# Expert weights in pages by kind, two pages of down weights, and tables of chosen tokens per quad

## The chip, the cores and the metric

The kernel runs on one core of a Trainium2 chip, all in f32. The metric is the device time of one execution in microseconds (us); the median of several executions is compared.

## The reference, cut to what matters

Two layers of an encoder on 256 tokens of width 1024. Each layer has four token mixers (short convolution, S5, latent attention, Hyena), gates that merge them, cross attention, and last a mixture of 32 experts, of which each token takes two out of one group. Only the last part is rebuilt by the change:

```python
g_idx = jnp.argmax(g_logits, axis=-1)
top_v, top_i = lax.top_k(e_logits, TOP_K)          # in the chosen group of 8
e_w = jax.nn.softmax(top_v, axis=-1) * g_w
combine = jnp.sum(jax.nn.one_hot(expert_id, N_EXPERTS) * e_w[..., None], axis=1)
for g in range(N_GROUPS):
    hid = silu(einsum('td,edf->tef', t, w_gate[sl])) * einsum('td,edf->tef', t, w_up[sl])
    out = out + einsum('tef,efd->td', hid * combine[:, sl, None], w_down[sl])
```

The weights of one expert are 1024x256 for gate and up and 256x1024 for down, 1 MiB each; a layer's experts are 96 MiB, all of which are read.

## The kernel before

**Expert stage.** The 32 experts go in 8 quads of 4 (`QUADS`, `QUAD`), and each expert has 32 slots for tokens (`SLOTS`); a path for crowded experts (`with pe.Else()`) exists and a flag skips it. VectorE makes `pick`, a 0/1 table of tokens against slots for all 32 experts, and `wpick`, the same times the weights; TensorE transposes `wpick` into `back` (`turn_slots`) during quad 0. Per quad q TensorE then does, in this order: the gate and up products (`gate_up`, L2093), the gather of quad q+1's tokens into `hg` (`gather`, L2083), the transposes of the hidden values (`turn_values`, L2100), the scatter of quad q-1 (`scatter`, L2118), and the down product (`come_down`, L2111). In the products the four experts of a quad take four strips of 32 columns of the array, so matmuls come in rounds of four. ScalarE makes silu and copies out of PSUM (L935, L943, L952, L957); VectorE multiplies gate and up (`expert_value`, L1577) and copies the second half of the down rows (L1591). After quad 7's scatter VectorE adds to `xT` (L1619).

**Pages.** `gates` (4 MiB) takes the low half of the contracted rows of gate and up of a quad, `wide` (4 MiB) the high half: a low page and a high page, in pieces of 4 KB per expert, kind and partition. The first layer has one page for down weights (four ring slots, `first_page`), the second layer two (`other_page`: ring slots 4 and 5, `memT`, `both_dft`). In this text a load of 4 MiB is called a low, high or down page.

**Order of the loads.** SyncE issues every weight load in an order written out by hand and waits for semaphores between them. Quad 0's pages go out during cross attention. After that, per quad q: low page when the low product of quad q-1 is done, high page when its high product is, then a down page when the down product that used its place is done. The next layer's ring loads stand behind the last of these.

**S5.** `s5_b_blocks` and `s5_c_blocks` build the second layer's S5 matrices in `gates`. In the first layer's quad 7 VectorE does this after the low product of quad 7 and before that quad's hidden values. The raw parameters, 1 MiB in pieces of 64 and 256 bytes, come into ring slot 4 between cross attention and the experts. `memT` holds the normed memory for both layers, `both_dft` the transform tables.

## Time and profile before

| | |
|---|---|
| median of 3 runs | 1513.23 us (1512.5 to 1514.71) |
| the profiled execution | 1512.9 us, of it 1511.0 us span |
| TensorE matmul busy | 1348.3 us (89%) |
| VectorE busy | 747.3 us (49%) |
| ScalarE busy | 467.9 us (31%) |
| HBM read | 325.75 MB, 216 GB/s over the span |

Times in the rows are counted from the span's start. PE is TensorE's matmuls, DVE VectorE, ACT ScalarE, POOL GpSimd, and SPq the queue on which SyncE issues transfers. A name such as psum<-hT,ring is what was written and read. "Idle before" with a name is who ended it. Several instructions of a row (x32) run one behind the other or, in strips, side by side; an f32 matmul stands as two.

### The profile page before, as it was taken

The page shows a single profiled execution, that of the slowest core. Times are in us where ns is not written, and L with a number is a line of the kernel's source. Part 1 is how long each engine was busy: PE and PEld are TensorE (multiplying, and loading weights), DVE is VectorE, ACT ScalarE, POOL GpSimd, SP SyncE. Part 2 cuts the span into 40 slices and gives each one's busy share as a digit, 9 for nine tenths or more (in the row PEclk, how much of TensorE's full clock was granted, in tenths as well). Part 3 has the DMA queues.
Part 4 walks back from the last instruction along what each step waited for, and adds up shares of the span by engine and source line. Part 5 has one row for each costly group of instructions (what it writes and reads, how often), then busy time and mean ns, then how long its engine had stood idle before and what let it go on. Part 6 is the DMA issues. An engine that isn't in the chain of part 4 may idle for free.

```text
span 1511.0 us, 19261 instructions
## 1 busy us (share of the span) xinstructions
PE 1348.3 (89%) x7867; PEld 1008.3 (67%) x7867; DVE 747.3 (49%) x1404; ACT 467.9 (31%) x932; POOL 26.1 (2%) x50
## 2 busy tenths in 40 slices
PE   7999999999999977776689999999999998766677
PEld 6778888867889743332268888888678887432344
DVE  6787987569831420200228968774896324000002
ACT  3633666352102310200035336762620022100011
POOL 5000000000000000000010000000000000000000
PEclk9999999999999988988899999999999999988899
DMA  9544444522374469999955454544205934999995
GB/s 239 163 119 140 129 129 133 147 97 71 112 263 182 140 270 414 412 413 414 409 153 164 119 144 135 137 133 138 102 30 165 334 108 173 400 413 413 414 406 208
DMA packets 191648, 328.12 MB, mean 217 GB/s; under 512 B 48810, under 2 KB 135416, under 8 KB 184387
## 3 DMA queue, kind: packets, MB, share of 16 engines
q1 hardware_dynamic: 189442, 324.68, 61.3%
q0 software_dynamic: 1536, 1.57, 0.5%
q8 instruction: 66, 1.08, 0.3%
q10 hardware_dynamic: 576, 0.57, 0.1%
q14 instruction: 28, 0.22, 0.0%
HBM read 325.75 MB, written 1.05 MB: 216 GB/s over the span
## 4 chain that ended last, share of the span: by engine, by line
PE 66%; DMA 21%; DVE 9%; ACT 2%; issue 2%; SPq 1%; DVEq 0%; ACTq 0%
PE psum L1677 42%; DMA wide<-in_moe_w_up 20%; PE psum L2093 6%; PE psum L1744 2%; PE psum L2037 2%; PE psum L1904 1%; PE psum L2118 1%; PE psum L1767 1%; PE psum L1731 1%; PE psum L1971 1%; PE psum L2083 1%; PE psum L1939 1%; PE psum L2111 1%; PE psum L1778 1%; DVE arena L1275 1%
## 5 line engine op out<-in xcount | busy, mean ns | idle before, releaser
L1677 PE MATMUL psum<-hT,ring 128*128 128x256 f32 x2464 | 542.2, 380 | 1.3 <-DVE hT L1149 1.3
L1677 PEld LDWEIGHTS psum<-hT,ring 128*128 128x128 f32 x2464 | 463.4, 189 | 76.6 <-issue 13.3
L2093 PE MATMUL psum<-wide,arena 128*32 128x512 f32 x512 | 85.3, 828 | 75.3 <-DMA wide<-in_moe_w_up 75.3
L1577 DVE TENSOR_TENSOR arena<-arena,psum 128x256 f32<-128x256 f32 x16 | 9.7, 609 | 239.8 <-ACT arena L943 239.8
L2093 PEld LDWEIGHTS psum<-wide,arena 128*32 128x32 f32 x512 | 19.6, 146 | 140.9 <-DMA wide<-in_moe_w_up 88.4
L1677 PE MATMUL psum<-wide,ring 128*128 128x256 f32 x512 | 113.2, 380 | 0.0
L662 ACT ACTIVATE arena<-psum 128x512 f32<-128x512 f32 (+2 forms) x76 | 41.2, 553 | 212.9 <-PE psum L1677 165.5
L2093 PE MATMUL psum<-gates,arena 128*32 128x512 f32 x512 | 70.0, 696 | 41.0 <-DMA gates<-in_moe_w_up 39.6
L1677 PEld LDWEIGHTS psum<-wide,ring 128*128 128x128 f32 x512 | 96.5, 190 | 14.2 <-issue 1.6
L1591 DVE COPY rope_t<-psum 128x512 f32<-128x512 f32 x16 | 11.1, 692 | 154.0 <-PE psum L2111 154.0
L943 ACT ACTIVATE arena<-psum 128x256 f32<-128x256 f32 x16 | 6.1, 383 | 252.6 <-PE psum L2093 252.6
L1275 DVE TENSOR_TENSOR_SCAN arena<-s_col,arena 128x256 f32<-128x256 f32 x128 | 81.1, 675 | 0.1
L2093 PEld LDWEIGHTS psum<-gates,arena 128*32 128x32 f32 x512 | 20.4, 124 | 88.4 <-issue 86.5
L2083 PEld LDWEIGHTS psum<-arena 128*128 128x128 f32 x512 | 61.6, 201 | 12.3 <-issue 12.3
L2083 PE MATMUL psum<-arena 128*128 128x128 f32 x512 | 64.4, 287 | 2.0 <-DVE arena L1549 2.0
L2118 PE MATMUL psum<-arena,rope_t 128*128 128x256 f32 x256 | 58.0, 380 | 1.8 <-DVE rope_t L1591 1.8
L2111 PE MATMUL psum<-ring,arena 128*32 128x512 f32 x448 | 58.2, 595 | 1.5 <-ACT arena L952 1.5
L662 ACT ACT_TABLE_LOAD x46 | 59.0, 1283 | 1.4 <-PE psum L1767 0.6
L1258 DVE TENSOR_TENSOR arena<-psum,arena 128x512 f32<-128x512 f32 x64 | 44.1, 689 | 27.8 <-PE psum L1731 14.1
L1677 PE MATMUL psum<-arena,ring 128*128 128x256 f32 x256 | 56.4, 380 | 0.0
L1677 PEld LDWEIGHTS psum<-arena,ring 128*128 128x128 f32 x256 | 48.5, 190 | 8.1 <-issue 1.7
L2118 PEld LDWEIGHTS psum<-arena,rope_t 128*128 128x128 f32 x256 | 47.4, 190 | 9.4 <-ACT rope_t L957 3.6
(362 smaller groups left out, 1755.5 us busy)
## 6 DMA issues: line engine op xcount, KB each, us to landing
ring<-in_w_in SPq DMA_DIRECT2D x64, 1024.0 KB, 6.0
ring<-in_moe_w_down SPq DMA_DIRECT2D x50, 1024.0 KB, 17.8
gates<-in_moe_w_gate SPq DMA_DIRECT2D x16, 2048.0 KB, 19.8
gates<-in_moe_w_up SPq DMA_DIRECT2D x16, 2048.0 KB, 24.5
wide<-in_moe_w_gate SPq DMA_DIRECT2D x16, 2048.0 KB, 19.3
wide<-in_moe_w_up SPq DMA_DIRECT2D x16, 2048.0 KB, 23.5
ring<-in_s_w_glu SPq DMA_DIRECT2D x8, 1024.0 KB, 5.0
ring<-in_w_mix_out SPq DMA_DIRECT2D x8, 1024.0 KB, 5.3
```

What stands on the lines that cost most here:

```text
L662: sc.activation(dst, src, func, **kw).then_inc(*sig.rise())
L1258: step(v.tensor_tensor(prod[:, 0], bu, cos, ALU.mult))
L1275: step(v.tensor_tensor_scan(prod[:, 1, ri], decays, prod[:, 0, ri], 0.0, ALU.mult, ALU.add))
L1677: ins = pe.matmul(out, w[:, k, c0:c0 + m], rhs[:, k, :], start=k == 0, stop=k == nk - 1)
L1731: ins = pe.matmul(psum[:, q, ri * T:(ri + 1) * T], bT[rows, ri * 2 * WT + d * WT + j, :], (u_fwd, u_bwd)[d][rows, j, :], start=True, stop= ...
L1744: ins = pe.matmul(psum[rows, 4, 0:T], cT[:, ri * 2 * WT + d * WT + j, rows], of[q][:, ri, :], start=n == 0, stop=n == 3)
L1767: ins = pe.matmul(b[:, q * T:(q + 1) * T], qT[0:rows, h, q * P:(q + 1) * P], kT[0:rows, h, :], start=True, stop=True)
L2037: ins = pe.matmul(b[:, h * XD:(h + 1) * XD], memT[:, k, t * P:(t + 1) * P], w[:, k, XD:], start=k == 0, stop=k == KT - 1)
L2083: ins = pe.matmul(psum[:, 2 + k // 4, (k % 4) * P:(k % 4 + 1) * P], h_tok[:, t, k, :], pick[:, t, QUAD * q:QUAD * (q + 1), :].rearrange("p ...
L2093: ins = pe.matmul(psum[rows, b, :].rearrange("p (a c) -> p a c", a=2), hg[:, h * (KT // 2) + k, rows], gu_page[page][:, e, :, k, :], start ...
L2111: ins = pe.matmul(psum[rows, 2 + i, :], hidT[:, f, rows], page[e][:, f * D + i * 512:f * D + (i + 1) * 512], start=f == 0, stop=f == 1)
L2118: ins = pe.matmul(psum[:, 4 + m // 2, (m % 2) * T:(m % 2 + 1) * T], y_row[:, m * P:(m + 1) * P], back[:, q, :], start=first and m % 2 == 0 ...
```

## The change

Pages are laid out by kind. Gate weights get six places of one expert each: the four of `gates`, one in `arena` (2048 to 4096) and one in `hT`; a quad uses four in turn, so half of the next quad's gate weights can be loaded ahead. Up weights get all of `wide`. Gate and up are products of their own, 256 columns wide, in banks 0 and 1. Pieces are 8 KB per expert and partition.

Both layers use two down pages (`down_page(q)`). `memT` and the transform tables are saved to an HBM tensor `kept` in the first layer and read back in the second; the second layer's S5 parameters are copied by GpSimd from HBM to `kept` at the start and read in two loads of 512 KB between gate and up of quad 7.

The room comes from `pick`, `wpick` and `back`, which are made per quad, two, one and two deep. The transposes of `wpick` move into `turn_values` and the copy to `back` into ScalarE's step behind it. The last down page is loaded and multiplied by output columns, with half a scatter after each half. The first ring loads of the second layer are put in slots 0 and 1, which come free after quad 6.

```diff
+        gate_slots = [gates[:, i * SLOT:(i + 1) * SLOT] for i in range(QUAD)] + [arena[:, SLOT:2 * SLOT], hT[:].rearrange("p k t -> p (k t)")]
+        up_page = view(wide, 0, QUAD, KT, FF)
+        def gate_slot(q, e):
+            return gate_slots[(QUAD * q + e) % len(gate_slots)]
...
+            def gate(l, q, half):
+                for e in (2 * half, 2 * half + 1):
+                    sp.dma_start(gate_slot(q, e), expert_of("moe_w_gate", l, QUAD * q + e)).then_inc(gate_loaded[2 if half else q % 2], 16)
+            def up(l, q):
+                sp.dma_start(up_page.rearrange("p e k c -> p e (k c)"),
+                             a["moe_w_up"][l][QUAD * q:QUAD * (q + 1)].rearrange("e (p k) c -> p e (k c)", p=P)).then_inc(*up_loaded.rise())
...
                 sp.wait_ge(*done(l, ("xa_o", 3)))
-                if l + 1 < DEPTH:
-                    load_s5_b(sp, l + 1)
-                    load_s5_c(sp, l + 1)
-                else:
-                    down(l, 1)
+                if l == 0:
+                    sp.wait_ge(saved, 6 * 16)
+                down(l, 1)
+                sp.wait_ge(*done(l, ("h_tok", 3)))
+                gate(l, 1, 0)
                 for q in range(1, QUADS):
-                    sp.wait_ge(*moe_low(l, q))
-                    gate_up(l, q, 0)
-                    sp.wait_ge(*moe_gu(l, q))
-                    gate_up(l, q, 1)
+                    sp.wait_ge(*moe_gate(l, q))
+                    gate(l, q, 1)
+                    if q + 1 < QUADS:
+                        gate(l, q + 1, 0)
+                    elif l + 1 < DEPTH:
+                        for half, loaded in ((0, s5_b_loaded), (1, s5_c_loaded)):
+                            cols = slice(1024 * half, 1024 * (half + 1))
+                            sp.dma_start(s5_raw[l + 1][:, cols], kept[2][:, cols]).then_inc(loaded[l + 1], 16)
+                    sp.wait_ge(*moe_up(l, q))
+                    up(l, q)
                     if q == QUADS - 1:
-                        sp.wait_ge(*moe_down(l, q - 1 if l + 1 == DEPTH else q))
-                        down(l, q, slice(0, D))
-                        down(l, q, slice(D, 2 * D), last_down_loaded[l])
-                    elif l + 1 < DEPTH:
-                        sp.wait_ge(*moe_down(l, q))
-                        down(l, q)
+                        sp.wait_ge(*moe_down(l, q - 1))
+                        down(l, q, slice(0, D // 2))
+                        down(l, q, slice(D // 2, D), last_down_loaded[l])
                     elif q < QUADS - 2:
                         sp.wait_ge(*moe_down(l, q))
                         down(l, q + 1)
...
+                if l == 0:
+                    load_s5_b(g, 1, view(kept[2], 0, 2, ALL_TILES, 16), saved)
+                    load_s5_c(g, 1, view(kept[2], 1024, 2, 2 * WT, 64), saved)
+                    g.wait_ge(mem_scaled, KT)
+                    g.dma_start(kept[0], memT[:].rearrange("p k t -> p (k t)")).then_inc(saved, 16)
+                    g.wait_ge(angle_step, 11)
+                    g.dma_start(kept[1][:, 0:6 * P + TT * W], tables).then_inc(saved, 16)
...
                 for q in range(QUADS):
+                    if q + 1 < QUADS:
+                        if q:
+                            v.wait_ge(*moe_hg(l, 2 * q))
+                        pick_quad(q + 1)
+                    if q:
+                        v.wait_ge(*moe_turn(l, q))
+                    weigh_quad(q)
                     last = q == QUADS - 1 and l + 1 < DEPTH
                     if last:
-                        v.wait_ge(*moe_low(l, QUADS))
+                        v.wait_ge(*moe_gate(l, QUADS))
                         ready_link(v.memset(b_blk, 0.0))
                         s5_b_blocks(l + 1)
                         s5_c_blocks(l + 1)
                     v.wait_ge(*act["silu"](l, q + 1))
-                    result("hid", expert_value(q % 2), settle=False)
+                    v.wait_ge(*moe_up(l, q + 1))
+                    result("hid", expert_value(), settle=False)
...
+                def gate_up(b, weights):
+                    for k in range(KT):
                         for e in range(QUAD):
                             rows = slice(SLOTS * e, SLOTS * (e + 1))
+                            ins = pe.matmul(psum[rows, b, 0:FF], hg[:, k, rows], weights(e)[:, k * FF:(k + 1) * FF], start=k == 0, stop=k == KT - 1)
...
+                come_down(down_page(QUADS - 1), (0,)).then_inc(*moe_down.rise())
                 pe.wait_ge(*act["y"](l, QUADS))
+                pe.wait_ge(*act["back"](l, QUADS))
+                for ins in scatter(QUADS - 1, tiles=range(KT // 2)):
+                    ins.then_inc(*moe_out.rise())
+                pe.wait_ge(last_down_loaded[l], 16 * QUAD)
+                come_down(down_page(QUADS - 1), (1,)).then_inc(*moe_down.rise())
                 pe.wait_ge(*vec["yrow"](l, QUADS))
-                for ins in scatter(QUADS - 1):
+                for ins in scatter(QUADS - 1, tiles=range(KT // 2, KT)):
                     ins.then_inc(*moe_out.rise())
```

## Rows read from the trace of the kernel before

**Rows 1.** Page: GB/s that the DMA engines moved, in 40 slices of 37.8 us.

```profile
GB/s 239 163 119 140 129 129 133 147 97 71 112 263 182 140 270 414 412 413 414 409 153 164 119 144 135 137 133 138 102 30 165 334 108 173 400 413 413 414 406 208
```

**Rows 2.** Page: the chain that ended last, shares by line.

```profile
PE psum L1677 42%; DMA wide<-in_moe_w_up 20%; PE psum L2093 6%; PE psum L1744 2%; PE psum L2037 2%; PE psum L1904 1%; PE psum L2118 1%; PE psum L1767 1%; PE psum L1731 1%; PE psum L1971 1%; PE psum L2083 1%; PE psum L1939 1%; PE psum L2111 1%; PE psum L1778 1%; DVE arena L1275 1%
```

**Rows 3.** Windows, first layer: us, busy us per engine, granted clock, DMA share, GB/s.

```profile
520.00:525.00 5.00, 4.40 (x41) 3.73 (x38) 2.50 (x13) 1.67 (x4) 0.00 (x0) 1.00 1.16 149
535.00:540.00 5.00, 4.31 (x42) 1.65 (x45) 1.24 (x2) 1.88 (x2) 0.00 (x0) 1.00 0.00 0
540.00:545.00 5.00, 5.00 (x47) 2.44 (x40) 0.62 (x1) 1.35 (x3) 0.00 (x0) 1.00 0.71 242
```

**Rows 4.** Timeline of SyncE's queue: start, us, line, operation, tiles, count.

```profile
540.04 0.37 SPq L558 DMA_DIRECT2D gates<-in_moe_w_gate  x1
1283.75 0.38 SPq L558 DMA_DIRECT2D gates<-in_moe_w_gate  x1
```

**Rows 5.** DMA view of 730 to 753 us: packets, amount, rate, sizes.

```profile
DMA packets 2432, 9.40 MB, mean 409 GB/s; under 512 B 141, under 2 KB 141, under 8 KB 2431
```

**Rows 6.** DMA view of 714.5 to 721.5 us.

```profile
DMA packets 437, 2.97 MB, mean 424 GB/s; under 512 B 42, under 2 KB 42, under 8 KB 108
```

**Rows 7.** Timeline, first layer: the last `h_tok` products.

```profile
522.09 3.74 PE L2065 MATMUL psum<-hT,xT 128*128 128x128 f32 x32
```

**Rows 8.** Timeline of TensorE, first layer, quads 6 and 7; in brackets the wait before.

```profile
717.03 5.98 PE L2093 MATMUL psum<-wide,arena 128*32 128x512 f32 x32 [4.79 <-DMA wide<-in_moe_w_up]
722.93 3.84 PE L2083 MATMUL psum<-arena 128*128 128x128 f32 x32
730.38 3.64 PE L2111 MATMUL psum<-ring,arena 128*32 128x512 f32 x32
737.32 3.64 PE L2093 MATMUL psum<-gates,arena 128*32 128x512 f32 x32 [3.30 <-DMA gates<-in_moe_w_up]
748.95 5.38 PE L2093 MATMUL psum<-wide,arena 128*32 128x512 f32 x32 [8.00 <-DMA wide<-in_moe_w_up]
```

**Rows 9.** The same of the second layer: quad 6's high half, last scatter.

```profile
1460.41 6.33 PE L2093 MATMUL psum<-wide,arena 128*32 128x512 f32 x32 [6.48 <-DMA wide<-in_moe_w_up]
1494.37 3.69 PE L2118 MATMUL psum<-arena,rope_t 128*128 128x256 f32 x16 [0.91 <-DVE rope_t L1591]
```

**Rows 10.** Timeline, end of the first layer's expert stage.

```profile
763.08 0.60 ACT L957 ACTIVATE rope_t<-psum 128x512 f32<-128x512 f32 x1 [6.67 <-PE psum L2111]
763.08 0.69 DVE L1591 COPY rope_t<-psum 128x512 f32<-128x512 f32 x1 [7.59 <-PE psum L2111]
763.91 3.69 PE L2118 MATMUL psum<-arena,rope_t 128*128 128x256 f32 x16 [0.91 <-DVE rope_t L1591]
```

**Rows 11.** Timeline of VectorE beside quad 7: first and last of the S5 blocks.

```profile
741.47 1.76 DVE L1585 MEMSET gates<- 128x2048 f32 x1 [6.70 <-PE psum L2093]
749.05 2.05 DVE L1096 TENSOR_SCALAR gates<-ring,small 128x512 f32<-128x512 f32 x4
754.89 0.60 DVE L1577 TENSOR_TENSOR arena<-arena,psum 128x256 f32<-128x256 f32 x1 [3.78 <-ACT arena L943]
```

**Rows 12.** Timeline, first layer: the gather of quad 0.

```profile
530.21 5.44 PE L2083 MATMUL psum<-arena 128*128 128x128 f32 x32 [1.01 <-DVE arena L1549]
```

**Rows 13.** Timeline of TensorE: S5 products, first and last of eight rounds.

```profile
77.11 0.41 PE L1744 MATMUL psum<-ring,arena 128*32 128x256 f32 x2
78.65 0.39 PE L1744 MATMUL psum<-ring,arena 128*32 128x256 f32 x2
```

**Rows 14.** Timelines of SyncE's queue, GpSimd and TensorE near the start.

```profile
14.85 8.16 SPq L497 DMA_DIRECT2D ring<-in_s_b_im  x1
26.03 74.33 SPq L552 DMA_DIRECT2D ring<-in_w_in  x12
29.81 0.55 POOL L654 DMA_DIRECT2D bias<-in_moe_b_expert  x1
44.60 7.17 PE L1677 MATMUL psum<-hT,ring 128*128 128x256 f32 x32
```

## What the change does to the time: the prediction

> **What bounds the kernel now.** I read four views in this order. The slices of the page [rows 1] show two plateaus of 400 GB/s and more, slices 15 to 20 and 34 to 39: the expert stage of either layer. The chain that ended last [rows 2] has two large terms: 42% on TensorE's projections (L1677), which the change leaves alone, and 20% on the expert weights that land in `wide`. So inside the expert stage transfers set the pace; outside of it TensorE does. The windows [rows 3] show that the first plateau begins late: from 535 to 540 us nothing moves, and the stretch from 520 to 525 goes to the small pieces of the S5 parameters (149 GB/s at a share of 1.16). The plateau starts when quad 0's low half has been multiplied and SyncE issues again, at 540.04 and 1283.75 [rows 4]; by its share of 0.71 in 540 to 545 the engines move from 541.45, 1.4 us behind the issue.
>
> The rate inside the plateau has two values. Where only the low and high pages move, every packet is 4 KB and the rate is 409 GB/s [rows 5]; where a down page moves, 329 of 437 packets are 8 KB and it is 424 [rows 6]. Less the 66 packets of 4 KB in it (0.27 MB at 409) that is 425 for 8 KB.
>
> **The change, part by part.** I write t6 for the start of the last weight product of quad 6 (high half before, up page after).
>
> *Earlier loads.* Count what must move before t6 (1 MiB is 1.0486 MB). First layer before: low and high pages of quads 1 to 6, 48 MiB, down pages 1 to 5, 20 MiB. Second layer before: the same 48, down pages 2 to 6, 20. After, in both layers: second gate halves 1 to 6, 12, first gate halves 2 to 7, 12, up pages 1 to 6, 24, down pages 2 to 6, 20. It is 68 MiB in all four cases. What is loaded earlier pays only behind t6, where 11 MiB remain instead of 16 in the first layer (with 1 MiB of S5 parameters, now inside the plateau) and 10 instead of 12 in the second. The early loads themselves are free: down page 1 takes the place of the S5 pieces in the queue, ahead of 520 [rows 3], and the gate half follows after the `h_tok` products end at 525.8 [rows 7]; 6 MiB at 409 to 425 take 15 us, done near 533, ahead of 540.
>
> *Packets.* Gate and up pieces become 8 KB runs. Of the 68 MiB, 48 (50.3 MB) move from 409 to 425 GB/s: 123.1 to 118.4 us, **4.6 us earlier per layer**. Check of the method: 541.45 + 123.1 + 49.3 (20 MiB at 425) = 713.9, and the high product of quad 6 starts at 717.03 [rows 8]; second layer 1285.2 + 172.4 = 1457.6 against 1460.41 [rows 9]. So 3 us pass from the mean last byte to the product, which I keep. Does the queue run dry on the way? After up page q lands, 20 us of work are queued (down q+1, second half q+1, first half q+2); up page q+1 is issued 6 us after it and down page q+2 about 18. So no, until the end: up page 7 waits for the product of up page 6, and only 4.9 us (second gate half 7) and, in the first layer, 2.6 us of S5 parameters lie before it.
>
> *Tail of the first layer.* Before, from 717.03 to the end of the last scatter at 767.60 [rows 8, 10]: 50.6 us. After, from t6: up product 5.9 (as 717.03 to 722.93, behind a wait; 3.6 without one); gather 7, turn 6, scatter 5, down 6 as from 722.93 to 734.02, 11.1, with two more transposes at the gather's 0.12 each: 17.2; gate 7 as the low half 7, 3.6: 20.8. Up page 7 is there: issued at t6+5.9, moving 1.4 later, 9.9 us long, 3 to land: 20.2. But VectorE makes the next layer's S5 blocks when gate 7 is done, ahead of the hidden values in its order: it starts 0.5 after the product and needs 9.6 us (741.47 to 751.10) [rows 11]. Before, the 8.00 us wait for the high page [rows 8] covered that; now nothing does. So the hidden values end at 20.8 + 0.5 + 9.6 + 0.6 = 31.5, where up product 7 would have let them end at 25. Turn, four transposes, 0.7: 32.2. TensorE has waited 7 us, and a gather behind a stretch of little TensorE work took 5.44 against 3.84 [rows 8, 12], so scatter 6 gets 3.6 + 1.6: 37.4. Half the down product (half of 3.64) 1.8, copy and its hand-overs 0.9 (the 0.91 ahead of the last scatter) [rows 10], half the scatter 1.85, second half down 1.8, copy 0.9, half scatter 1.85: 46.5. **Gain 4.1**; without VectorE's wait 6.5 + 1.6 more.
>
> *Tail of the second layer.* Before 1460.41 to 1498.06, 37.7 us [rows 9]. After: 6.3 + 11.3 + gate 3.6 + up 3.6 = 24.8 (up page 7 lands by 20.6), hidden 0.7, turn 0.7, scatter 3.6, then 1.8 + 0.9 + 1.85 + 1.8 + 0.9 + 1.85: 38.9. **Loss 1.2**: splitting the last down by columns adds a hand-over to a chain that TensorE bounds. The last down columns land by t6 + 31 and are wanted at 34; only were their 2 KB packets 3 us slower than 10.3 (4 MiB at 409) would they count. No row has such packets inside the plateau.
>
> *At nothing.* Gate and up as 256-column products: per quad twice 16 rounds of four; the S5 products of the same form take a round every 0.22 us [rows 13], so 3.5 us each, as before. The full tables of chosen tokens on VectorE and 16 transposes go; their pieces, four a quad of 128 elements a row, run while TensorE waits for pages; without that wait they would cost under 2.8 us a quad (each takes less than the 0.69 of a copy of 512 [rows 10]). The copies of memory, tables and S5 parameters to HBM run in the projections of the first layer, memory and tables come back in those of the second, where slices move 30 to 164 GB/s [rows 1]; bound 0 to 2 us if a ring load is caught.
>
> **Sum.** 4.6 + 4.6 + 4.1 - 1.2 = 12.1 us. The profiled execution took 1512.9 (span 1511.0), 0.3 under the median of 1513.23, so I go by the difference: 1513.2 - 12.1 = **1501 us**.
>
> **Rivals.** *A: the end follows the last byte*, not TensorE's chain: VectorE's wait is covered after all or smaller, and the tails shrink with the bytes. First layer 60 MiB at 409 and 24 at 425 are 213.0 us; 74 at 425, 5 at 409 are 195.4: 17.6. Second layer 203.1 to 192.9: 10.2. Dry queue ahead of up page 7, off: 2.8 and 5.8 (it moves at t6+7.3 and t6+7.7, the work before it ends at t6+4.5 and t6+1.9). 19.2 in all: 1494 us. Against it: the order of VectorE's instructions is fixed. Chance 0.14.
>
> *B: packet size is not what made rows 6 faster* but, say, where the down weights lie. Then both 4.6 are gone: 1510 us. For it: the two rates stand for two tensors as well as for two sizes. Against it: 4 KB at 409 is 160 ns per packet on one of 16 engines, 8 KB at 425 is 308, as a fixed part of 12 ns would make it. Chance 0.12. The Trainium skill, "DMA: Bandwidth & Descriptors", section "Where 436 GB/s comes from", says that for HBM to SBUF the HBM side, some 358 GB/s per core, binds; by that rule the plateau has one limit, packet size changes nothing and the time is that of B. Rows 5 and 6 both lie above that limit.
>
> *C, slower: TensorE's instructions bound the split products.* Twice as many matmuls and weight loads per quad; if a round of four 256-column products took as long as one of 512 (eight in 3.64 [rows 8], less their filling 0.43 us), up 6, gate 7 and up 7 would each take 3.5 more: 7 in the first layer (up 7 hides behind VectorE) and 10.4 in the second, 1501 + 17 = 1518 us. It makes the kernel slower once a round takes over 0.37 us (0.22 + 0.21 x 12.1/17). Rows 13 speak against it. Chance 0.07.
>
> *D, slower: the S5 copy starves the first projections.* GpSimd issues it at 30.4, beside the ring loads that SyncE issues from 26.03 on and TensorE wants from 44.60 on [rows 14]. The layer's own S5 load held SyncE for 8.16 us there. If HBM to HBM doubles that, 16 us pass; shared by turns with the ring loads, these come at most 16 us late, and the slack of the first is the 18.6 us from issue to use less its own passage. It decides where the copy holds the engines beyond that: each further us is one of stall, and past 30 us the kernel is slower, up to 1530. Chance 0.06. The skill's same page, "Specifications", says that DMA pieces below 512 B are read, modified and written; these are of 64 and 256 B. No row shows a copy from HBM to HBM.
>
> **How the numbers follow.** Forecast 0.61 (1498 to 1504), A 0.14, B 0.12, C 0.07, D 0.06. A measurement of this kernel can tell about 0.2%, 3 us. Faster: forecast, A and half of B, 0.79; same: the other half of B and the edge of D, 0.08; slower 0.13. The range goes from below A to B's upper edge, 1491 to 1512, and leaves out C and D.
>
> **What would show it.** Right: nearly all packets of 8 KB at 420 to 427 GB/s; a quad every 29.6 us; up product 6 at 712 and near 1456; VectorE's S5 blocks between gate product 7 and the hidden values with TensorE idle some 7 us; rounds of 0.22 us. Wrong: a quad every 30.4 us or more; transfers that stop before quad 6; up page 7 landing behind gate product 7; gaps in the first projections.

## The result, and the profile after

| | before | after |
|---|---|---|
| median, first comparison | 1513.23 us (1509.68 to 1515.01, 7 runs) | 1508.74 us (1506.12 to 1511.26, 7 runs) |
| ratio of after to before | | 0.9971, 95% interval 0.9960 to 0.9981 |
| the same comparison again | 1514.24 us (17 runs) | 1508.35 us (6 runs), 0.9961 (0.9948 to 0.9973) |
| the profiled execution | 1512.9 us, span 1511.0 | 1506.29 us, span 1504.3 |

The kernel is faster by 4.5 us, where 12.1 were forecast: the direction was right, the size was not. The page of the changed kernel (span, slices, queues, costliest groups):

```profile
span 1504.3 us, 21449 instructions
...
GB/s 241 192 119 164 169 131 121 148 108 61 113 270 177 221 339 422 420 421 420 301 171 145 118 164 115 140 133 154 85 48 165 318 126 211 415 420 421 421 361 173
...
q8 instruction: 74, 1.21, 0.3%
...
L2146 PE MATMUL psum<-wide,arena 128*32 128x256 f32 x1024 | 85.9, 509 | 110.0 <-DMA wide<-in_moe_w_up 110.0
```

The plateaus of [rows 1] now stand at 420 to 422 GB/s. TensorE still waits for the expert weights in `wide`: 110.0 us over 16 up products, 7 us each. The queue q8, of kind "instruction", has 74 packets of 16 KB, where before it had 66. I read them as fetches of TensorE's code, as their number follows TensorE's instructions in the runs below; they matter later. To see where 4.5 us remain of 12.1, both traces are cut at the points that the prediction used (t6 is the start of the last weight product of quad 6). The last column is the trace of a second execution of the changed kernel.

| stretch | forecast | first pair of traces | second execution |
|---|---|---|---|
| start to first gate product | 0 | -2.4 | -0.5 |
| to t6, first layer | -4.6 | -2.8 | -2.8 |
| t6 to end of last scatter | -4.1 | -4.3 | -4.1 |
| to first gate product, second layer | 0 | **+3.7** | **+3.7** |
| to t6, second layer | -4.6 | -2.7 | -2.6 |
| t6 to end of last scatter | +1.2 | +0.6 | +0.6 |
| to the end of the span | 0 | **+1.4** | **+1.1** |
| sum | -12.1 | -6.7 | -4.6 |

The first line is chance, not the change. It is one stretch of lower granted clock near the start, which the kernel before had, the first trace after had not and the second had again. Windows of 22 to 26 us, in that order (busy time of each engine, granted clock, DMA share, GB/s):

```profile
22.00:26.00 4.00, 4.00 (x13) 3.21 (x12) 3.55 (x9) 0.00 (x0) 0.13 (x1) 0.57 0.84 79
```

```profile
22.00:26.00 4.00, 4.00 (x20) 3.54 (x19) 3.04 (x8) 0.47 (x1) 0.67 (x2) 1.00 0.87 102
```

```profile
22.00:26.00 4.00, 4.00 (x13) 3.21 (x12) 3.12 (x8) 0.00 (x0) 0.59 (x2) 0.60 0.86 93
```

So the second execution is the better account. Timeline of TensorE and VectorE after, first layer, quad 7 to the second layer's first products (start, length, what, idle time before and its releaser); this answers to [rows 8, 10, 11]:

```profile
731.88 3.64 PE L2146 MATMUL psum<-wide,arena 128*32 128x256 f32 x64
732.59 1.76 DVE L1630 MEMSET gates<- 128x2048 f32 x1 [2.82 <-PE psum L2146]
...
740.18 2.05 DVE L1128 TENSOR_SCALAR gates<-gates,small 128x512 f32<-128x512 f32 x4
742.26 0.60 DVE L1615 TENSOR_TENSOR arena<-arena,psum 128x256 f32<-128x256 f32 x1
742.92 0.69 PE L2157 MATMUL psum<-ident,arena 128*128 128x128 f32 x2 [7.40 <-DVE arena L1615]
...
756.01 1.99 PE L2175 MATMUL psum<-arena,rope_t 128*128 128x256 f32 x8 [0.81 <-DVE rope_t L1637]
760.26 3.56 PE L1760 MATMUL psum<-ident,gates 128*128 128x128 f32 x16 [2.26 <-issue]
763.66 3.62 PE L1744 MATMUL psum<-hT,ones 128*128 128x256 f32 x16
```

The inner part is as forecast: up product 7 runs straight behind gate 7, VectorE builds the S5 blocks first, and TensorE stands idle for 7.40 us. The last two lines are not: after the last half scatter nothing holds TensorE that the profile names ("issue"), yet it waits 2.26 us, and then sixteen transposes take 3.56 us. The same places before (end of the first layer, then of the second):

```profile
768.52 1.97 PE L1712 MATMUL psum<-ident,gates 128*128 128x128 f32 x16 [0.92 <-issue]
```

```profile
1499.69 3.81 PE L2225 MATMUL psum<-latent,xT 128*128 128x128 f32 x32 [1.64 <-DVE xT L1619]
```

And the end of the second layer after, against the 1494.37 of [rows 9]:

```profile
1488.00 1.99 PE L2175 MATMUL psum<-arena,rope_t 128*128 128x256 f32 x8 [0.81 <-DVE rope_t L1637]
1491.96 2.58 PE L2273 MATMUL psum<-latent,xT 128*128 128x128 f32 x21 [1.97 <-issue]
1495.46 1.39 PE L2273 MATMUL psum<-latent,xT 128*128 128x128 f32 x11 [0.92 <-issue]
```

Measured from the last hand-over (the start of the last scatter block, which a copy releases), TensorE's next product comes 4.61 and 5.32 us later before, 4.25 and 3.96 after, although 16 products stood between before and only 8 after. What stands behind the scatter in the code is the branch around the path for crowded experts, and the DMA view has a fetch of TensorE's code there. (At the end of the second layer before, the row names VectorE's additions to `xT` as what ended the 1.64 us. That end alone doesn't tell the two causes apart.) After, 757.4 to 758.9 us:

```profile
DMA packets 123, 0.14 MB, mean 94 GB/s; under 512 B 0, under 2 KB 122, under 8 KB 122
...
q8 instruction: 1, 0.02, 5.3%
```

One packet; 5.3% of 16 engines over 1.5 us is 1.27 us. It starts at 757.5, 1.5 us behind the hand-over, and TensorE goes on 1.5 us after it has ended. In the four ends of a layer in these two traces TensorE goes on 1.4 to 1.6 us after such a packet has ended. While TensorE idles the granted clock still stands at 1.00. When it goes on, from 760 to 764 us, it has the lower level (1.2 GHz) most of the time, where before it stayed at 1.00 from 768 to 772. Windows after (clock is the third number from the right):

```profile
758.00:760.00 2.00, 0.00 (x1) 0.00 (x0) 0.69 (x1) 1.23 (x3) 0.00 (x0) 1.00 0.80 197
760.00:762.00 2.00, 1.74 (x8) 1.74 (x9) 0.00 (x0) 0.59 (x1) 0.00 (x0) 0.54 1.05 343
762.00:764.00 2.00, 2.00 (x12) 1.98 (x11) 0.00 (x0) 1.34 (x4) 0.00 (x0) 0.60 1.06 346
```

So of the +3.7 us, 1.3 are longer idle time and 1.6 the clock behind it (3.56 against 1.97 us for the same sixteen transposes). Another 0.7 come from a stretch at the lower clock round the second layer's gather of quad 0, which was longer after than before (0.66 of the full clock from 1265 to 1275 us, against 0.83 from 1270 to 1280) and differed from run to run. At the end of the kernel TensorE stops twice behind the branch, 1.97 and 0.92 us, where before it stopped once, 1.64; that is most of the +1.4. The theory for the experiments: **the column split shortens what stands in front of the branch, but the branch and its code fetch run from the hand-over, so the split's gain turns into idle time and a lower clock.** Rivals: the reload of `memT` and the tables, or VectorE's additions, hold TensorE there.

### The profile page after: what moved, and what is told of

Read it like the earlier page. It is cut to its first block, busy times and chain, and to the rows that moved or that the text cites. A ratio compares the mean times of both kernels' runs of the same rounds, so it can differ in the third digit from the quotient of the medians.

```text
span 1504.3 us, 21449 instructions
## 1 busy us (share of the span) xinstructions
PE 1338.9 (89%) x8891; PEld 1044.8 (69%) x8891; DVE 752.5 (50%) x1456; ACT 468.7 (31%) x940; POOL 32.6 (2%) x56
## 4 chain that ended last, share of the span: by engine, by line
PE 67%; DMA 19%; DVE 9%; issue 2%; ACT 2%; SPq 0%; DVEq 0%; ACTq 0%
PE psum L1725 43%; DMA wide<-in_moe_w_up 19%; PE psum L2146 6%; PE psum L1792 2%; PE psum L2090 2%; PE psum L2175 2%; PE psum L1952 1%; PE psum L2136 1%; PE psum L1815 1%; PE psum L1779 1%; PE psum L2168 1%; PE psum L2021 1%; PE psum L1989 1%; PE psum L1744 1%; PE psum L1826 1%
## 5 line engine op out<-in xcount | busy, mean ns | idle before, releaser
L2146 PE MATMUL psum<-wide,arena 128*32 128x256 f32 x1024 | 85.9, 509 | 110.0 <-DMA wide<-in_moe_w_up 110.0
L2146 PEld LDWEIGHTS psum<-wide,arena 128*32 128x32 f32 x1024 | 40.4, 145 | 154.8 <-DMA wide<-in_moe_w_up 115.8
L973 ACT ACTIVATE arena<-psum 128x512 f32<-128x512 f32 x32 | 19.1, 597 | 238.5 <-PE psum L2136 238.5
L2146 PE MATMUL psum<-gates,arena 128*32 128x256 f32 x704 | 58.1, 379 | 1.4 <-ACT arena L973 1.4
L700 ACT ACTIVATE wide<-psum 128x512 f32<-128x512 f32 x36 | 21.1, 597 | 90.6 <-PE psum L1725 72.9
```

The lines of the kernel that those rows point to most:

```text
L700: sc.activation(dst, src, func, **kw).then_inc(*sig.rise())
L973: sc.activation(hg[:, 4 * i:4 * i + 4, :], psum[:, 2 + i, :].rearrange("p (k s) -> p k s", k=4), ACT.Identity).then_inc(*act["hg"].rise())
L2146: ins = pe.matmul(psum[rows, b, 0:FF], hg[:, k, rows], weights(e)[:, k * FF:(k + 1) * FF], start=k == 0, stop=k == KT - 1)
```

## The experiments

**The packets.** The gate and up loads cut into two halves of their columns, so pieces of 4 KB as before the change, all else as after:

```diff
-                    sp.dma_start(gate_slot(q, e), expert_of(...)).then_inc(...)
+                    for c in (slice(0, SLOT // 2), slice(SLOT // 2, SLOT)):
+                        sp.dma_start(gate_slot(q, e)[:, c], expert_of(...)[:, c]).then_inc(...)
...
```

> The changed kernel with the gate and up loads in pieces of 4 KB instead of 8 KB (each load issued as two halves of its columns); bytes, order, places and waits stay. Theory 1 (the packet size is what moved the plateau's rate): the stretch from the first gate product to the up product of quad 6 goes back from 177.9 to about 180.7 us in the first layer and from 177.6 to 180.4 in the second, the rate in the windows of 30 us from 421 to 413 GB/s, and the kernel loses 5 to 6 us against the changed one. What the prediction reckoned (4.6 us per layer) would be 9. Rival (the rate came from the order of the loads or from fewer waits of the queue, and not from the size of the pieces): within 1 us of the changed kernel.

Measured: 1516.29 us (1.0017 of before, 1.0007 to 1.0028), 7.9 over the changed kernel. From the first gate product to t6 it took 182.4 and 182.2 us against 177.9 and 177.8. Windows of 30 us in the plateau, 4 KB pieces first, then after:

```profile
620.00:650.00 30.00, 19.86 (x212) 12.40 (x212) 3.24 (x11) 2.73 (x6) 0.00 (x0) 0.84 1.02 413
```

```profile
620.00:650.00 30.00, 21.28 (x212) 12.88 (x212) 2.11 (x6) 2.73 (x6) 0.00 (x0) 0.84 1.01 421
```

In this window a packet of 4 KB takes 162 ns and one of 8 KB 313 (medians), so the smaller one carries its bytes 3.5% more slowly. Packet size is the cause, and it is worth 4.5 us per layer, close to the 4.6 of the prediction and above the 2.8 that I expected for this run. (The run also issues twice as many loads. The kernel before, with pieces of 4 KB in fewer and larger loads, had 164 ns in the same window, so their number isn't what slows the packets.) So something else in the change takes back 1.7 us per layer ahead of t6: with 4 KB pieces the changed kernel needs 182.4, the kernel before 180.7.

**The split of the last down.** Both halves of the product first, then one scatter:

```diff
                 come_down(down_page(QUADS - 1), (0,)).then_inc(*moe_down.rise())
-                pe.wait_ge(*act["y"](l, QUADS))
-                pe.wait_ge(*act["back"](l, QUADS))
-                for ins in scatter(QUADS - 1, tiles=range(KT // 2)):
-                    ins.then_inc(*moe_out.rise())
                 pe.wait_ge(last_down_loaded[l], 16 * QUAD)
                 come_down(down_page(QUADS - 1), (1,)).then_inc(*moe_down.rise())
+                pe.wait_ge(*act["y"](l, QUADS))
+                pe.wait_ge(*act["back"](l, QUADS))
                 pe.wait_ge(*vec["yrow"](l, QUADS))
-                for ins in scatter(QUADS - 1, tiles=range(KT // 2, KT)):
+                for ins in scatter(QUADS - 1):
                     ins.then_inc(*moe_out.rise())
```

> Undoes the column split of the last quad's end alone: the loads stay split by columns, but both halves of the down product run first and the scatter follows in one piece of 16 products, as in the kernel before. Theory 1 (TensorE's start in the next stage hangs on the branch around the crowded path: in all four ends of a layer its next product came 4.0 to 5.3 us after the start of the scatter that followed the last hand-over, 763.91 to 768.52, 1494.37 to 1499.69, 756.01 to 760.26, 1488.00 to 1491.96, whether 16 products or 8 stood between): the last hand-over moves from 756.0 to about 753.0 in the first layer (748.7 + two half products of 1.8 + a copy of 0.7) and from 1488.0 to about 1485.0 in the second, and the next stage starts 3 us earlier each time, at about 757.3 and 1489: 5 to 6 us less than the changed kernel, also because the idle time before the next stage falls to about 0.9. Rival 1 (the next stage follows the end of the scatter): the one scatter ends at 753.0 + 3.7 = 756.7 against 758.0: 1.3 us per layer, 2.6 in all. Rival 2 (the split pays, as it was costed in the first layer): 1 to 2 us slower.

Measured: 1501.46 us (0.9919, 0.9906 to 0.9932), 6.9 below the changed kernel run beside it. Its TensorE at both ends:

```profile
753.50 3.69 PE L2175 MATMUL psum<-arena,rope_t 128*128 128x256 f32 x16 [0.91 <-DVE rope_t L1637]
757.54 1.97 PE L1760 MATMUL psum<-ident,gates 128*128 128x128 f32 x16 [0.35 <-issue]
...
1482.01 3.69 PE L2175 MATMUL psum<-arena,rope_t 128*128 128x256 f32 x16 [0.91 <-DVE rope_t L1637]
1486.05 2.58 PE L2271 MATMUL psum<-latent,xT 128*128 128x128 f32 x21 [0.35 <-issue]
```

4.04 us from hand-over to next product at both ends, as the theory wanted; the scatter now covers 3.69 of them, and the transposes run at the full clock. The rival that the next stage follows the scatter's end gave 2.6 us, the one that the split pays gave a loss; both fall. (The second stop at the end of the kernel, 0.92 us in the changed kernel, is 0.34 here.)

**The branch itself.** Two kernels: TensorE's branch ahead of the last hand-over, and no branch on TensorE, which leaves out its part of the path for crowded experts.

```diff
+                with pe.If(flag < 1): ...
+                with pe.Else(): ...
                 pe.wait_ge(*vec["yrow"](l, QUADS))
                 for ins in scatter(QUADS - 1, tiles=range(KT // 2, KT)):
                     ins.then_inc(*moe_out.rise())
-                with pe.If(flag < 1): ...
-                with pe.Else(): ...
```

> The changed kernel with TensorE's branch around the crowded path put ahead of its last wait (for the copied second half of the down rows) and of the last half scatter. Crowded experts would no longer come out right, as that path would overwrite rows that the last half scatter still reads; with this data the path is skipped. Theory 1 (the branch and the code fetch behind it, which begin 1.5 us after the last hand-over and release TensorE 1.4 to 1.6 us after the fetch has ended, make the idle 2.3 us between the last scatter and the next stage): the fetch of code now runs beside the copy and the half scatter, the idle time falls from 2.26 and 1.97 to under 0.5 us in both layers, the second layer's first products run at the full clock (the half clock of 760.2 to 763.6 is gone, 1.6 us), and the kernel gains 4 to 6 us over the changed one. Rival 1 (what is fetched is the next stage's code as such, wherever the branch stands, or TensorE waits for the additions of VectorE): the idle time stays at about 2 us and the time within 1 us of the changed kernel. Rival 2 (the branch, now ahead of the half scatter, holds that one up instead): the hand-over comes later by what the next stage gains.

```diff
-                with pe.If(flag < 1):
-                    pe.sem_inc(more_pe.sem, MORE * MORE_PE)
-                    pe.sem_inc(more_over.sem, 1)
-                with pe.Else():
-                    ...
+                pe.sem_inc(more_pe.sem, MORE * MORE_PE)
+                pe.sem_inc(more_over.sem, 1)
```

> The changed kernel without TensorE's part of the crowded path and without its branch: the two semaphores are raised and the next stage follows in line. The crowded path, which this data skips, is left out on TensorE. Theory 1 (branch and code fetch behind it): the idle time before the next stage falls from 2.26 and 1.97 us to under 0.5, as with the early branch, and 4 to 6 us are gained. Rival (TensorE waits there for something else, such as VectorE's additions or the reload of the memory and the tables): the idle time stays at 2 us or more and the time within 1 us of the changed kernel.

Measured: 1504.40 us (0.9940, 0.9928 to 0.9952) and 1503.76 us (0.9933, 0.9919 to 0.9947). The changed kernel's runs stood beside another set of the kernel before, so ratios are compared (0.9961): 3.2 and 4.2 us of 1513 gained, at or a little under the lower end of what was expected. By the intervals either gain may be off by some 2.5 us; the rows are clearer. TensorE of the kernel without branch, then of the one with the early branch:

```profile
760.64 1.99 PE L2175 MATMUL psum<-arena,rope_t 128*128 128x256 f32 x8 [0.81 <-DVE rope_t L1637]
762.47 1.91 PE L1760 MATMUL psum<-ident,gates 128*128 128x128 f32 x16
```

```profile
760.40 1.99 PE L2175 MATMUL psum<-arena,rope_t 128*128 128x256 f32 x8 [2.01 <-issue]
762.24 1.91 PE L1760 MATMUL psum<-ident,gates 128*128 128x128 f32 x16
```

Without the branch no idle time is left and the transposes are at 1.91 us, with the reload and VectorE's additions where they were; at the end of the second layer, too, the next product follows with no idle time, 1.83 us behind the hand-over. The branch is the cause, and these rivals fall. Put early it costs 2.01 us of idle time ahead of the half scatter instead of 0.81, so a part of Rival 2 holds: 1.2 of it moved rather than went. The Trainium skill, "Runtime: NRT & Kernel Launch", section "Instruction fetch mechanics", says that a taken branch whose target lies outside the engine's window of code forces a fetch before execution can go on. The packets and idle times above agree.

**VectorE's S5 blocks** behind the hidden values of quad 7:

```diff
-                    if last:
-                        v.wait_ge(*moe_gate(l, QUADS))
-                        ...
                     v.wait_ge(*act["silu"](l, q + 1))
                     v.wait_ge(*moe_up(l, q + 1))
                     result("hid", expert_value(), settle=False)
+                    if last:
+                        v.wait_ge(*moe_gate(l, QUADS))
+                        ...
```

> Moves one block of VectorE's program: in the first layer's last quad the second layer's S5 matrices are built behind the hidden values of that quad instead of ahead of them. By the trace of the changed kernel TensorE stands idle from 735.5 to 742.92 (7.40 us, ended by VectorE), and its next scatter then takes 4.95 us at the lower clock instead of 3.62. Theory 1 (the matrices on VectorE are what holds the tail, as the prediction had it): hidden values at 736.1, turn at 736.8, scatter to about 741, first half of the down product at 741, the second at 745 to 746; the last hand-over waits for VectorE, which builds from 736.7 to about 746 and copies after that, so it comes at about 747.5 to 748.5 instead of 756.0: 7.5 to 8.5 us less than the changed kernel. Rival (the last down page's landing sets the end): the last piece landed at 742.1 in the changed kernel, so it would cost at most 1 us of this. Rival 2 (the idle time only moves to the start of the second layer, because the S5 matrices or the ring loads come later): 0 to 2 us.

Measured: 1499.71 us (0.9907, 0.9893 to 0.9921), 8.6 below the changed kernel. Its timeline:

```profile
737.58 0.60 DVE L1615 TENSOR_TENSOR arena<-arena,psum 128x256 f32<-128x256 f32 x1 [5.88 <-PE psum L2146]
...
738.73 3.62 PE L2175 MATMUL psum<-arena,rope_t 128*128 128x256 f32 x16
...
746.13 2.05 DVE L1128 TENSOR_SCALAR gates<-gates,small 128x512 f32<-128x512 f32 x4
748.91 0.69 DVE L1637 COPY rope_t<-psum 128x512 f32<-128x512 f32 x1 [0.73 <-PE psum L2168]
...
753.96 2.45 PE L1760 MATMUL psum<-ident,gates 128*128 128x128 f32 x16 [2.32 <-issue]
```

From t6 to the last hand-over it takes 36.0 us instead of 44.5: the 7.40 us of idle time and the scatter at the lower clock (4.95 us after, at a granted clock of 0.50 from 742 to 746; 3.62 here, at 1.00) are gone, and VectorE's own work now ends just ahead of the copy that needs it (748.18 against 748.91). The 2.32 us at the branch stay, so the two costs are separate.

**Both remedies**, with the C blocks behind the copy of the down rows:

> Both remedies together: one scatter of 16 products at the end of each layer, and in the first layer the S5 matrices of the second behind the hidden values of quad 7, with the last of them (the C blocks, 2.05 us) behind the copy of the down rows, so that this copy doesn't wait for them. If the two terms add (theory 1): first layer, down product from 742.3 to 746, copy to 747, next stage 4.0 us after it at 751 against 760.3 in the changed kernel and without the half clock behind it; second layer 2.6 us and the end 1.4 us, as in the run with one scatter: 1490 to 1494 us, some 15 to 18 less than the changed kernel. Rival (they share one wait, so that one gives nothing where the other is made): about 1499, as each alone.

Measured: **1492.03 us** (0.9855, 0.9841 to 0.9869), 21 us below the kernel before and faster than either. Against the changed kernel that is 16.0 us by the ratios, where the two alone gave 6.9 and 8.6, 15.5 together: the terms add.

```profile
749.71 3.69 PE L2176 MATMUL psum<-arena,rope_t 128*128 128x256 f32 x16 [0.97 <-DVE rope_t L1636]
753.83 1.97 PE L1761 MATMUL psum<-ident,gates 128*128 128x128 f32 x16 [0.43 <-issue]
```

**The late page.** What takes back time ahead of t6? The chain of the changed kernel has the up pages one behind the other; start plus length is the landing:

```profile
627.72 23.08 DMA wide<-in_moe_w_up
...
656.28 24.34 DMA wide<-in_moe_w_up
...
686.54 25.16 DMA wide<-in_moe_w_up
```

650.80, 680.62, 711.70: 29.8 and then 31.1 us. Before, the pages landed 30.4 apart to the end, in both layers. In the second layer after it is 31.1 for page 6 too. Two causes were open, the order of the loads round quad 6 and the fetches of TensorE's code: the change has more of these (7 before and 11 after between first gate product and t6, first layer), since products 256 columns wide need twice the instructions. A first trial moved the code by a few instructions:

```diff
-                for k in range(4):
+                for k in [*range(4)] * 3:
```

> Tests why up page 6 lands 1.3 us late in both layers (31.1 us behind page 5, where pages 2 to 5 follow at 29.8). The transposes of the tokens and of the memory at the very start, 32 in all, are made three times, into the same place, which puts 64 transposes (some 128 to 256 instructions) more ahead of all that follows on TensorE and so moves where the pieces of 16 KB of TensorE's code are fetched. In the changed kernel a fetch at 688.91 took one DMA engine for 1.1 us, and from the next landing on every second load came 1.2 us late; in the second layer the same after the fetch at 1424.2. Theory A (that fetch makes the page late): with other places of the fetches the lateness moves to another quad, or goes. Theory B (it comes from the order of the loads around quad 6): page 6 again 31.1 us behind page 5 in both layers. The start is some microseconds longer, so the time as such says nothing.

Measured: page 6 again 31.2 and 31.0 us behind page 5, by which Theory B stood. But the first uneven landing came right behind a fetch again, at other times (fetches at 689.6 and, in the second layer, 1434.7, where the changed kernel had 688.9 and 1424.2), so it decided nothing. Next the number of fetches was changed both ways, up by making each gather three times over, down by leaving out half of each gather and the scatters of quads 1 to 5. These three runs are single executions (1511.24, 1533.93 and 1497.52 us), read only for their landings.

```diff
-                        for t in range(TT):
+                        for t in [*range(TT)] * (3 if n is None else 1):
```

> The changed kernel with each gather of the quads made three times over into the same place: 64 more float32 instructions of TensorE per quad counting loads and products once, some 8 KB of code, in time that TensorE spends waiting for the up page (10 us per quad). No load, place or wait is changed. In five traces so far the uneven landings around quad 6 began behind the ninth or tenth fetch of TensorE's code since the first weight product, whatever the start of the code was. Theory A (the number of fetches, each of which takes one DMA engine for 1.1 us, makes the page late once one engine has had two of them): with some 2.3 to 2.5 fetches per quad instead of 1.85 the ninth or tenth comes near 650 to 665, so page 5 lands 31.0 to 31.2 us behind page 4 and page 6 about 29.8 behind page 5, unless a third hit follows. Theory B (the order of the loads around quad 6): page 6 alone is late, 31.1 us behind page 5, and pages 2 to 5 follow at 29.8.

```diff
-                        for t in range(TT):
+                        for t in range(1):
...
-                        for ins in scatter(q - 1, q == 1):
+                        for ins in scatter(q - 1, q == 1) if q == 1 or q == QUADS - 1 else ():
```

> The other direction: the gathers take only the first 128 tokens, and the scatters of quads 1 to 5 are left out, so these parts of the expert sum are missing; loads, places and waits stay. That is some 2 fetches of code fewer up to quad 6. Theory A (number of fetches): the ninth or tenth comes near 710 to 730 instead of 689, behind or just at page 6, so page 6 lands 29.8 us behind page 5 like the others and the up product of quad 6 starts 1.3 us earlier in both layers (176.5 us behind the first gate product instead of 177.8). Theory B (order of the loads): page 6 31.1 us behind page 5 as before.

The chain with more code, pages 3 to 6 of the first layer:

```profile
608.71 23.63 DMA wide<-in_moe_w_up
...
636.11 27.44 DMA wide<-in_moe_w_up
...
669.93 23.48 DMA wide<-in_moe_w_up
...
697.18 26.04 DMA wide<-in_moe_w_up
```

Landings at 632.34, 663.55, 693.41, 723.22: page 4 is late by itself (31.2), pages 5 and 6 follow at 29.9 and 29.8. In the second layer page 5 is the late one (31.3). With less code, pages 5 and 6:

```profile
658.82 23.97 DMA wide<-in_moe_w_up
...
689.17 23.47 DMA wide<-in_moe_w_up
```

682.79 and 712.64, 29.85 apart, and no page is late in either layer. From up product 0 to t6 that is 173.1 us against 174.4 (first layer), 173.0 against 174.2 (second); the 176.5 expected from the first gate product missed, because with half a gather that product comes earlier while up page 0 does not (178.3). Theory B falls: the order of the loads was the same in all three. The counts of code packets, from the first gate product to t6, for after and for less code:

```profile
q8 instruction: 11, 0.18, 0.4%
```

```profile
q8 instruction: 9, 0.15, 0.3%
```

What makes the page late can be read from its increments. The program counts sixteen for a load, and the trace has the time of each; I read them as the shares of the 16 DMA engines. First layer of the changed kernel: page 5 has eight of them from 678.72 to 678.83 us and eight from 680.23 to 680.62. Page 6 has eight from 708.50 to 708.65, six from 709.99 to 710.41 and two at 711.58 and 711.70. The first eight are 29.8 apart, as for the pages before; only the two last ones are later. Each fetch in the plateau puts one more share some 1.5 us behind, and it stays behind: one of sixteen in page 1, three in page 2, eight in page 5, with as many fetches ahead of each (the one at 536.4 is not counted, as the loads did not run yet). A page lands with its last share. So the second to the eighth fetch add next to nothing; the ninth and the tenth fall on two engines that are behind already, and page 6 lands 1.3 us late.

The other traces agree. Eight, six and two are the counts of page 6 in both layers of the eight traces with 8 KB pieces and whole gathers and scatters, made once. With more code page 4 of the first layer, behind nine fetches, has eight on time, seven once late and one twice (663.55). With less code page 6 has eight and eight, behind eight fetches on eight engines. The kernel before has nine on time and seven once late, behind seven. So a second fetch on the same engine makes a page late, and more fetches make it likelier; the count alone doesn't decide. What assigns a fetch to an engine stays open. The prediction of the place was rough (page 4, not 5, in the first layer). The Trainium skill, "Runtime: NRT & Kernel Launch", section "Instruction fetch mechanics", calls the cost of crossing a block of 16 KiB mostly hidden. TensorE's own time agrees: the gate product beside the fetch at 536.4 took 3.66 us, the up product behind it 3.64. The transfers do not: here a crossing takes a DMA engine for 1.1 us (3.4% of 16 engines over 2 us at 688.5), and the page waits for the slowest.

The second execution of the changed kernel, in the last column of the table above:

> The changed kernel once more, beside the kernel before on one chip, to see which parts of the difference come back. In the first pair of traces the time up to the first weight product of the first layer was 2.4 us shorter (533.9 against 536.3 us), all of it before 45 us, where the granted clock was at its lower level from 22 to 26 us in the kernel before and not in the changed one. If that is a state of the clock at the start that any run can have, the first weight product can come at 533.9 or at 536.3; if the change makes it, it comes at 533.9 again. The ratio should be 0.996 to 0.998 as before.

Measured: 1508.35 us. The first gate product came at 535.8, so the 2.4 us of the first pair are the clock's and not the change's.

## Why the prediction was wrong where it was

- **Earlier loads pay nothing ahead of t6, the S5 copy does no harm (D), rounds of 256 columns keep their pace (C):** borne out. Gate product 7's rounds stand 0.22 us apart, and the first projections show no gap beyond the clock's.
- **Packets, 4.6 us per layer:** the mechanism was right and the size, 4.5, as well, by the kernel with 4 KB pieces; B falls. The Trainium skill, "DMA: Bandwidth & Descriptors", section "Where 436 GB/s comes from", has the HBM side bind at some 358 GB/s; here one core moved 413 or 421, by packet size alone. But only 2.8 reached t6.
- **"Gate and up as 256-column products ... 3.5 us each, as before", costed at nothing: this step failed.** I asked for their time on TensorE only. Their code is longer, and its fetches share the DMA engines with the weights. With ten in a plateau instead of seven, two fell on engines that one had already put behind: 1.3 us per layer, and "a quad every 29.6" became 29.8 with one of 31.1. Some 0.4 of the 1.7 us stay unexplained.
- **Tail of the first layer, 4.1:** measured 4.1 to 4.3, by the forecast's own links: VectorE's blocks, 7.4 us of idle time, the scatter at the lower clock. A falls: the last piece of the last down page had landed at 742.1, ahead of the hidden values (742.9), so the end hung on VectorE.
- **Tail of the second layer, -1.2:** measured -0.6.
- **Everything behind the last scatter, left out of the sum: this step failed most.** I ended both tails at the end of the last scatter and took it that the next stage follows by the same idle time. It follows the branch, which runs from the last hand-over. Halving the scatter behind the hand-over bared 1.3 us, the clock then cost 1.6 more in the first layer in both traces of this kernel, and at the end of the kernel it was 1.1 to 1.4. The split, which the sum had at little, cost 6.9 us in all.
- **The chances:** those named for "faster", 0.61, 0.14 and half of 0.12, add to 0.81 and not to 0.79. Nothing else rests on it.

Together, by the second execution: 3.8 us too much for the transfers and 4.8 too little for the two boundaries, less 0.5 at the start and 0.6 in the second tail, are the 7.5 us between 12.1 and 4.6.

## What to carry to other kernels

End a forecast of a stage at the first product of the next one, not at the last of its own: ask what TensorE does between, above all where a branch stands, and keep enough work between the last hand-over and the branch to cover it (here 4 us). A stall that a bound transfer used to cover, like VectorE's blocks here, should be moved in the same change that speeds up the transfer. Doubling the instructions of a stage that waits for transfers is not free only because the engine has time: its code comes over the same DMA engines, and a load is done only when the slowest of them is.

## What the runs showed of the hardware that was not expected

- From the last hand-over to the first product behind a branch on TensorE: 3.8 to 5.3 us in twenty ends of a layer (ten traces), with 8 or 16 products between; without the branch no idle time at all.
- An idle time of 1.8 to 2.3 us ahead of the second layer was followed by the lower clock in four of seven traces (0.54 and 0.60 in the windows above), one of 0.35 to 0.92 us in none of three. What decides between the four and the three stays open.
- A packet of 16 KB of code took a DMA engine for 1.0 to 1.1 us inside the weight stream (0.9 to 1.7 behind a branch). It put that engine's share of all later loads there some 1.5 us behind; a page landed 1.3 us later only when a second packet fell on the same engine.
- Pieces of 8 KB moved at 421 GB/s, of 4 KB in the same order at 413 (with the down weights at 8 KB in both).
